# Low parts of the weights in the state-space layer: from GpSimd to VectorE, one operation of 1024 columns per unit

**Profile.** How to read it: one execution, slowest core, us unless ns; L and a number is a source line. 1 busy time by engine, 2 the same in 40 slices (tenths; PEclk the granted TensorE clock), 3 DMA queues, 4 the chain that set the end, 5 groups by cost and what they waited for, 6 DMA issues and landing times.

```text
span 2590.2 us, 36665 instructions
## 1 busy us (share of the span) xinstructions
PE 2523.6 (97%) x15184; PEld 2179.7 (84%) x15184; DVE 1165.9 (45%) x1688; ACT 993.7 (38%) x1548; POOL 1016.0 (39%) x759
## 2 busy tenths in 40 slices
PE   7999999999999999899999899999999999999999
PEld 5888888778888887899999899999996776788887
DVE  6454452165445423789899533111234554512211
ACT  4333333343333333444444333222335564523321
POOL 3444444334444443243333245444433010544443
PEclk9999999999999999999999999999999999999999
DMA  4333333223333332122222133232322000333332
GB/s 138 101 101 107 94 105 99 90 78 105 110 95 101 107 90 74 58 66 66 66 60 64 58 90 98 90 90 90 90 69 80 17 25 18 98 98 98 92 96 90
DMA packets 63574, 217.68 MB, mean 84 GB/s; under 512 B 8432, under 2 KB 10864, under 8 KB 63408
## 3 DMA queue, kind: packets, MB, share of 16 engines
q1 hardware_dynamic: 57248, 202.05, 26.0%
q10 hardware_dynamic: 6160, 13.28, 1.6%
HBM read 213.20 MB, written 2.10 MB: 83 GB/s over the span
## 4 chain that ended last, share of the span: by engine, by line
PE 84%; DVE 10%; issue 3%; ACT 2%; DMA 0%; POOL 0%; DVEq 0%; ACTq 0%
PE psum L405 74%; DVE sb_mix_lo L2239 1%; DVE sb_xs L2110 1%; PE psum L503 1%; PE psum L521 1%; PE psum L1060 1%; PE psum L663 1%; DVE sb_top L2536 1%; PE psum L417 1%; PE psum L1026 1%; DVE sb_lift L2082 1%; DVE sb_ct L2110 1%; PE psum L1028 0%; PE psum L1005 0%; DVE sb_rinv L1728 0%
## 5 line engine op out<-in xcount | busy, mean ns | idle before, releaser
L378 POOL TENSOR_TENSOR sb_w_lo<-sb_w_raw,sb_w_hi 128x512 fp32r<-128x512 f32 x754 | 1014.9, 1369 | 1551.3 <-ACT sb_w_hi L1189 1550.8
L405 PE MATMUL psum<-sb_h_hi,sb_w_hi 128*128 128x512 f32 (+1 forms) x2648 | 810.1, 347 | 34.9 <-DVE sb_h_lo L1737 21.7
L405 PE MATMUL psum<-sb_h_lo,sb_w_hi 128*128 128x512 f32 (+1 forms) x2648 | 791.2, 340 | 0.0
L405 PE MATMUL psum<-sb_h_hi,sb_w_lo 128*128 128x512 f32 (+1 forms) x2648 | 788.5, 339 | 0.0
L1189 ACT ACTIVATE sb_w_hi<-sb_w_raw 128x1024 fp32r<-128x1024 f32 x377 | 395.8, 1055 | 492.1 <-PE psum L405 326.3
L405 PEld LDWEIGHTS psum<-sb_h_hi,sb_w_hi 128*128 128x128 f32 x2648 | 456.5, 189 | 104.4 <-issue 25.4
L405 PEld LDWEIGHTS psum<-sb_h_lo,sb_w_hi 128*128 128x128 f32 x2648 | 455.4, 189 | 57.7 <-issue 4.1
L405 PEld LDWEIGHTS psum<-sb_h_hi,sb_w_lo 128*128 128x128 f32 x2648 | 455.2, 189 | 56.0
L405 PE MATMUL psum<-sb_mix_hi,sb_w_hi 128*128 128x264 f32 (+1 forms) x1424 | 414.9, 337 | 14.6 <-DVE sb_mix_lo L2562 3.4
L405 PE MATMUL psum<-sb_mix_lo,sb_w_hi 128*128 128x264 f32 (+1 forms) x1424 | 410.3, 334 | 0.0
L405 PE MATMUL psum<-sb_mix_hi,sb_w_lo 128*128 128x264 f32 (+1 forms) x1424 | 408.9, 333 | 0.0
(11 more groups left out here) (299 smaller groups left out, 2362.5 us busy)
## 6 DMA issues: line engine op xcount, KB each, us to landing
sb_w_raw<-in_weights SPq DMA_DIRECT2D x377, 512.0 KB, 3.6
sb_decay<-in_decay ACTq DMA_DIRECT2D x16, 640.0 KB, 3.8
sb_resid<-in_x SPq DMA_DIRECT2D x4, 512.0 KB, 9.8
sb_s<-in_decay ACTq DMA_DIRECT2D x16, 128.0 KB, 3.9
out<-sb_resid SPq DMA_DIRECT2D x8, 256.0 KB, 2.1
sb_s<-in_positions ACTq DMA_DIRECT2D x1, 256.0 KB, 9.1
sb_cols<-in_cols ACTq DMA_DIRECT2D x1, 158.5 KB, 4.6
sb_table<-in_rope_table ACTq DMA_DIRECT2D x1, 132.0 KB, 3.4
```

Of the source, the lines that this page charges most:

```text
L378: low = e.tensor_tensor(g.w_lo[:, u % 4, at], g.w_raw[:, u % 2, at], g.w_hi[:, u % 4, at].bitcast(F32), ALU.subtract)
L405: mm = e.matmul(g.psum[0:m, at + b, 0:wd], w[:, slot, P * i:P * i + m], xs[:, tile, c:c + wd], start=first and n == 0, stop=last and n == 2)
```

**Starting point.**

| | before |
|---|---|
| median of 3 runs | 2593.23 us (2591.46 to 2596.2) |
| the profiled execution's own time | 2591.96 us |
| its span in the trace | 2590.2 us |
| TensorE (PE) busy | 2523.6 us, 97% |
| VectorE (DVE) busy | 1165.9 us, 45% |
| ScalarE (ACT) busy | 993.7 us, 38% |
| GpSimd (POOL) busy | 1016.0 us, 39%, of which 1014.9 us in 754 operations on the low parts, 1369 ns each |
| load of one unit of weights, 512 KB | 377 of them, 3.6 us from issue to landing (median) |
| mean granted clock of TensorE | 0.996 of full speed |

**Task.**

```python
def ssd_mixer(h, w_in, conv_w, conv_b, dt_bias, a_log, d_skip, norm_g, w_out):
    zxbcdt = h @ w_in
    z, xbc, dt = jnp.split(zxbcdt, [SSD_D_INNER, SSD_D_INNER + SSD_CONV_DIM], axis=-1)
    xbc = jax.nn.silu(causal_depthwise_conv_2(xbc, conv_w, conv_b))
    xs, b_in, c_in = jnp.split(xbc, [...], axis=-1)
    dt = jax.nn.softplus(dt + dt_bias)
    a_cs = jnp.cumsum(dt * a)                       # per chunk
    y_diag = einsum(cb * decay, xs * dt)            # inside a chunk
    states = einsum(b, xs * dt * decay_to_end)      # of a chunk, then a scan over chunks
    y_off = einsum(c, prev) * decay_from_start
    y = y_diag + y_off + xs * d_skip
    g = y * jax.nn.silu(z)
    g = g * lax.rsqrt(jnp.mean(g * g, axis=-1, keepdims=True) + EPS) * norm_g   # per group
    return g @ w_out
```

**Patch.** VectorE makes the low parts of the 42 units that ScalarE splits in the steady groups (units from `U_SSD + 9` up to `U_SSD + 50`), one operation of 128 x 1024 per unit. It does so at six places in its order in each group: behind each of the four convolutions, ahead of the states and behind them. GpSimd leaves these units out and goes on when VectorE has made the last of them.

```diff
--- before.py
+++ after.py
@@ -368,6 +368,9 @@
 
 
 
+VECTOR_LOW = (U_SSD + GROUP + LEAD, U_SSD + GROUP * GROUPS + LEAD)
+
+
 def pool_low(g, e, first, last):
 
     S = g.S
@@ -382,7 +385,9 @@
 
 def pool_program(g, e):
     S = g.S
-    pool_low(g, e, 0, U_MLA + 8)
+    pool_low(g, e, 0, VECTOR_LOW[0])
+    e.wait_ge(S["w_lo"], VECTOR_LOW[1])
+    pool_low(g, e, VECTOR_LOW[1], U_MLA + 8)
     e.wait_ge(S["w_lo"], U_MLA + 8)
     e.wait_ge(S["unit"], U_Q + 3)
     e.memset(g.v_all[:, QT, :], 0.0).then_inc(S["v_pad"], 1)
@@ -2241,6 +2246,17 @@
                         ALU.subtract).then_inc(S["mix2"], 1)
 
 
+def dve_ssd_weights_low(g, e, u):
+
+    S = g.S
+    if u < VECTOR_LOW[0]:
+        return
+    e.wait_ge(S["w_hi"], u + 1)
+    e.wait_ge(S["w_lo"], u)
+    e.tensor_tensor(g.w_lo[:, u % 4, :], g.w_raw[:, u % 2, :], g.w_hi[:, u % 4, :].bitcast(F32),
+                    ALU.subtract).then_inc(S["w_lo"], 1)
+
+
 def dve_ssd_setup(g, e, grp):
     if grp:
         dve_ssd_gated(g, e, grp - 1, 0)
@@ -2255,7 +2271,9 @@
     dve_ssd_gate(g, e, grp, 1)
     if grp:
         dve_ssd_squares_low(g, e, grp - 1)
+    dve_ssd_weights_low(g, e, U_SSD + GROUP * grp + 4 + LEAD)
     dve_ssd_states(g, e, grp)
+    dve_ssd_weights_low(g, e, U_SSD + GROUP * grp + 5 + LEAD)
 
 
 def dve_ssd(g, e):
@@ -2304,6 +2322,7 @@
                 dve_ssd_low(g, e, grp - 1)
             if not last:
                 dve_ssd_conv(g, e, grp + 1, h, range(2 if h == 1 else 0, 4))
+                dve_ssd_weights_low(g, e, U_SSD + GROUP * (grp + 1) + h + LEAD)
         dve_ssd_skip(g, e, grp, 1)
         if not last:
             dve_ssd_setup(g, e, grp + 1)
```

**Forecast.** TensorE sets the pace in steady groups (58.94 of 60 us busy); the new chain, 30.0 + 6.1 + 6.9 + 7.4, takes 50.4 us against 49.35. Seven groups give 7 us, so 2600 us, between 2591 and 2612.

**Outcome.** Slower: a run takes 1.8% more time than it did.

| | before | with the change |
|---|---|---|
| median | 2593.73 us (4 runs) | 2640.83 us (2639.99 to 2641.43, 4 runs) |
| ratio, 95% interval | | 1.0183 [1.017, 1.0196] |
| span of the profiled execution | 2590.2 us | 2639.4 us |

The change makes the kernel 47 us slower. The lines of the kernel have moved by 3 to 19, so L405 of before (the matmuls of the units) is L410 now, L706 (the first matmul of a mask) is L711, L1388 (the decays from the start) is L1393.

What follows compares the result with a forecast made beforehand.

Steps and rivals of the forecast that it cites:

- the right chain: Steady groups: late low parts delay loads, splits and squares, making a group 50.4 us against 49.35; seven groups give 7 us.
- VectorE's sum hardly moves: Steady groups, VectorE: about 7.3 us added per group, 7 us of slowing by GpSimd given back.
- The low part is ready later, and a load stands behind it: Two raw buffers: VectorE makes the low part up to 10 us later; behind the fourth stands a 3.6 us load.
- The sum of the squares on VectorE waits for the first of them: Behind the fourth low part: load 3.6 us, split 1.05 and squares 1.17, for which VectorE waits.
- then load, split, exponentials and weights, 7.4: Last term of a group's round, behind the fifth low part: 7.4 us, closing the sum at 50.4 us against 49.35.
- The other side, 2587 us: Loads land in the shadow of VectorE's other work, TensorE's 0.9 us per group fall away; faster by over 0.2%: 0.08.

**Why the prediction named the right chain and a seventh of its price.**

The main cause: in each of seven groups TensorE waits some 5 us for exponentials ("the decays from the start") that ScalarE computes only behind a split of weights, and that split waits for a load which starts only when VectorE has made the fifth low part of the group. What waits on TensorE is the first "mask" of the group, four short matmuls that write the PSUM area from which ScalarE reads those exponentials' input; behind it in TensorE's order stand 42 matmuls of the weights and then the product with the state.

The seven waits are 34.6 us. Behind each of them TensorE ran at its lower clock first (granted clock 0.50 where measured): the seven runs of 42 matmuls took 48.3 us against 35.9, which is 12.4 more, and the seven masks 1.11 us each against 0.47, some 4.5 more. That is 51.5 us. From the run of 42 ahead of the first wait to the long run of matmuls behind the last group the two traces differ by 51.2 us (446.0 against 394.7). Small waits for the gates, 1.8 us, went away there, and 12 matmuls near its end took 3.01 us instead of 1.74. Ahead of this stretch, where both kernels do the same, the profiled execution of the changed kernel was 2.0 us shorter, so that the spans differ by 49.2 us; the medians differ by 47.1.

It is shown by three runs. With ScalarE's decays put ahead of the split the kernel took 2593.8 us, and with the fifth low part made some operations earlier on VectorE 2593.86 us; the kernel before took 2592.13 us beside them, and the intervals of the ratios reach from 0.07% below it to 0.13% above. With only the fifth low part moved to VectorE, and the other five left on GpSimd, it took 2642.65 us.

Point by point:

- **VectorE's sum hardly moves: right.** The forecast counted 7.3 us added per group and 7 us given back, as GpSimd no longer slows VectorE's operations. VectorE's busy time over the whole kernel went from 1165.9 to 1165.0 us. The new operation was put at 1.22 us from operations of 528 and 768 columns; it took 1.218. The Trainium skill, page "VectorE: DVE Perf Modes", section on the TRN2 errata, gives (N+151)/0.96 ns for a float32 addition of two tensors of N columns; for this subtraction of 1024 columns that is an estimate of 1224 ns, and the trace agrees. The Trainium skill, page "SBUF — State Buffer", section "Who interferes with whom", says that a VectorE instruction with two SBUF inputs contends with a GpSimd instruction that reads SBUF. The traces agree: a subtraction of 528 columns took 1806 ns in the stretch with GpSimd at work and 698 in the stretch without, and a multiplication with one input in PSUM 949 and 945.
- **The low part is ready later, and a load stands behind it: right.** The forecast named a load behind the fourth and one behind the fifth low part of a group. Both are in the chain of waits, at 3.61 and 3.59 us.
- **The sum of the squares on VectorE waits for the first of them: right, and that wait alone cost nothing.** VectorE waited 2.61 us there. With the decays ahead of the split this wait stayed (10.3 us in four groups) and a group took 49.1 us against 49.35.
- **The step that failed: "then load, split, exponentials and weights, 7.4".** The forecast added up one round of a group: 30.0 us from the product with the state, which VectorE reads, to the fourth low part, 13.0 more to the end of the fifth, and 7.4 from there over ScalarE to VectorE's next weights. There it closed the round, at 50.4 us, and gave TensorE no place in it. The terms ahead of that held within 0.9 us (30.1 and 12.1 in the group shown), and VectorE did reach its weights 7.8 us behind the fifth low part (1311.55 against 1303.77). But then it waited 5.21 us for TensorE's next product, which opens the next round. TensorE works through its program in order: nothing ran on it between 1303.94 and 1308.93 us, though the low part of the 42 matmuls behind the mask was ready at 1291.69. So the path from the fifth low part runs over the load (3.6 us), the split (1.0), the decays (0.6), the mask (1.1), the 42 matmuls (6.3, the first of them at the lower clock, not 5.1) and the product (1.1), until VectorE reads it at 1317.47: 13.7 us, not 7.4. The forecast's 50.4 us per group plus these 6.3 are 56.7; a group took 56.6 (from 1253.07 to 1422.87 us, three groups). That the two meet so closely is in part luck, as the group shown took 55.9. The trace of the kernel before had the sign of it: there the decays were out only 0.9 us ahead of the mask, so a split that comes later by more than that holds up TensorE.
- **TensorE's clock was left out.** The forecast allowed for no stretch at the lower clock. A wait of 5 us was followed each time by 1.1 to 2.4 us of loss in the next 42 matmuls and 0.6 us in the mask, about a third of the whole loss.
- **The other side, 2587 us, did not come either.** The forecast gave it for loads that land in the shadow of other work, so that 0.9 us per group of TensorE's idle time fall away. With the decays ahead of the split, and with the fifth low part made earlier, no mask waited, and the time stayed at 2594 us. With the decays ahead of the split the seven groups were 1.7 us shorter together (342.2 us from the first run of 42 to the last, against 343.9), but 3.4 us were lost between the last of these runs and the long run of matmuls that follows it (54.3 against 50.9). Some 2.7 of them are matmuls at the lower clock. TensorE waits 2.82 us there in both kernels, for a residue of the layer's outputs that VectorE makes; behind that wait the granted clock was 0.50 from 1454.40 to 1459.00 us with the decays ahead of the split, and 1.00 in the kernel before. Why it fell in one and not in the other is open.

**What to carry to other kernels.**

An operation that frees a buffer has its price set by its place, not by its length: follow the buffer to its load, the load to the operation that waits for it, and then read that engine's order, for everything behind the waiting operation waits too. Close the loop through the engine that is the limit: see how early the late signal came before (here 0.9 us), list what stands in that engine's own order behind it, and add it, with the slower matmuls behind a pause. When a new chain turns up, moving one operation ahead of the wait, on either engine, tells quickly whether the work or the order is what costs.

**What the runs showed of the hardware beyond the forecast.**

Work taken from GpSimd cost VectorE nothing here: 51 us of operations came in and VectorE's busy time did not grow, as its operations with two SBUF inputs became shorter by about as much when GpSimd's 84 operations of 512 columns were gone. The return is not in proportion to what is moved: with one unit in six moved, 7 operations or 8.5 us came in and VectorE's busy time rose by 3.8 us (1169.7).

Behind each pause of about 5 us TensorE came back at its lower clock: the matmuls of the mask ran at 0.22 us each instead of 0.12, matmul pairs at 0.64 instead of 0.41, and the mean granted clock of the steady groups was 0.93 to 0.94 where it had been 1.00. Behind a pause of 2.8 us the traces show both: 12 matmuls took 3.01 us in the changed kernel and 1.74 in the kernel before.
